# Hybrid decoder layer with a top-2 mixture of experts: experts 24 to 31 are worked off with the fuller ones first

## The chip, the cores and the metric

The kernel is one launch on one core of a Trainium2 chip. The metric is the device time of that core in microseconds (us), from the first to the last instruction and what the runtime puts around it; lower is better. All data is float32 in HBM. One execution of each kernel is profiled; its rows are quoted below.

## The reference, cut to what matters

```
x (1, 256, 2048); per layer (there is one):
h   = rmsnorm(x);  p = h @ w_in                 # 2048 x 6,164 columns, cut into heads
mix = concat(conv(p), gated_linear_attention(p), forgetting_attention(p))
x   = x + mix @ w_out
t   = rmsnorm(x)
group      = argmax of 4 group logits of t       # top-1 group, weight = its softmax value
two experts = top 2 of the 8 expert logits inside that group, weights = softmax over the two
y[t] = sum over the two experts e of weight * (silu(t @ w_gate[e]) * (t @ w_up[e])) @ w_down[e]
out  = rmsnorm(x + y)
```

There are 32 experts (4 groups of 8). Each has w_gate and w_up of 2048 x 512 and w_down of 512 x 2048, so 12.58 MB of weights in float32. 256 tokens with two experts each are 512 assignments. The reference's router, run on the given inputs, gives these token counts for experts 0 to 31:

```
 0- 7:  3  7  2 11 12 28  3 16
 8-15:  6 38 13 51 35  7 12 24
16-23:  8  5  0  2  2  3  0  2
24-31: 29 14 14 11 42 30 32 50
```

Experts 18 and 22 get no token. Five experts get more than 32: numbers 9, 11, 12, 28 and 31. None gets more than 64.

## The kernel before, in words

The first part (until about 398 us) is dense: the input projection, the three mixers and the output projection. Its last step computes the router's logits (L1545).

**Router and tables (L1070 to L1150).** VectorE picks group and experts and writes a 0/1 matrix `mask` (token by expert). TensorE turns it into ranks and counts with small products into bank 1 (L1566 to L1571, semaphore `rank_done`). VectorE makes from the counts the number of blocks of each expert (`per_expert` column 1; a block holds up to 64 tokens, and experts 0 to 2 always get one) and whether it is loaded at all (column 2), and raises `blocks_counted`. TensorE multiplies these by the strictly triangular matrix `before` (L1654), which gives each expert the number of blocks and loads ahead of it. VectorE compares these with the block numbers (`passed`, `current`, L1123 to L1129, `passed_made`), and TensorE sums over the experts (L1657 to L1664): row 0, the sum of `passed`, is the number of the block's expert, rows 1 and 2 are its first block and its load. VectorE copies the sums, cuts expert numbers at 31 (L1139), derives offsets and the width flag, converts to integers and raises `tables_made` (L1150). `step` and `link` are helpers that make an engine wait for the instruction just issued; instructions without them only queue. After the tables' products TensorE runs `keep_warm(12)`, 24 records of dummy matmuls (L1256), before it looks at `tables_made`.

**The blocks (L1679 on TensorE, L1211 on VectorE, L764 on ScalarE).** Each engine loops over the blocks, 30 here, one for each expert with a token. A block is *wide* if it has more than 32 tokens, else *narrow*; every engine has code for both. For one block TensorE does: gate and up products over the first half of the 2048 inputs (`half(0)`, L1603), the same over the second half (`half(1)`, L1603), the gather of the next block's rows (L1584), transposes (L1624, L1593, L1701), the down products (L1636), and eight scatter products (L1648), which VectorE adds to `y` (L1235). After the last block there is a dummy gather (block 30), the final rmsnorm (L786, L1239, L1244) and the output's DMAs (L496).

**The weights.** SyncE issues the weights in order of the blocks. An expert's load is three parts of 4.19 MB, each of two DMAs: the first halves of gate and up (into two alternating homes, one of them `hT` and `arena`), the second halves (`wbuf` 1), and down (`wbuf` 2). Part by part it waits until the buffer is free: second halves of the next load once `half(1)` of the present block is done (`gu_done`), down once its down products are done, and the first halves of the load after next once `half(0)` is done (`gu_half`). Experts 0 and 1 come first whatever the tables say: all of expert 0 and the first halves of expert 1 are issued before the tables exist (L464 to L470), and the first halves of expert 2 are issued when `half(0)` of block 0 is done (L474, L475). Nothing else uses the big DMA queue there.

Of the kernel before, what the change touches and what calls it, by code (L numbers as in the profile page):

```python
# [26 lines left out]
I32 = mybir.dt.int32  # L27
U32 = mybir.dt.uint32
ALU = mybir.AluOpType
# [3 lines left out]
P = 128  # L33
# [4 lines left out]
def hybrid_layer(nc, x, norm1_g, w_in, conv_w, conv_b, conv_ln_g, conv_ln_b, gla_w2, gla_b2, gla_norm_g,  # L38
# [3 lines left out]
    TT = T // P  # L42
# [14 lines left out]
    NE = NG * EPG  # L57
# [3 lines left out]
    NARROW, WIDE = 32, 64  # L61
    PER_EXPERT = T // WIDE
    MAX_BLOCKS = NE + 2 * T // WIDE
# [25 lines left out]
    with ExitStack() as ctx:  # L89
# [20 lines left out]
        before = sb("before", [P, P])  # L110
        ones = sb("ones", [P, P])
# [3 lines left out]
        count = sb("count", [P, T])  # L115
# [98 lines left out]
        bank = [ctx.enter_context(nc.psum_tensor(f"bank{n}", [P, 512], F32)) for n in range(8)]  # L214
# [143 lines left out]
        def rcarve(n):  # L358
            ra[0] += n
            return rt[:, ra[0] - n:ra[0]]  # L360
# [28 lines left out]

        marks = rcarve(PER_EXPERT)[0:NE]  # L390
# [3 lines left out]
        current = rcarve(MAX_BLOCKS + 1)[0:NE]  # L394
# [10 lines left out]
        B_WIDE = B_TOKENS + MB  # L405
        N_BLOCKS, N_LOADS = B_WIDE + MB, B_WIDE + MB + 1
# [94 lines left out]
        def _(pool):  # L501
# [67 lines left out]
            pool.wait_ge(w_free[(ALL_HALVES - 1) % 3], FRONT_USES[(ALL_HALVES - 1) % 3])  # L569
            nc.gpsimd.memset(glog, -3e38).then_inc(arena_cleared, 1)  # L570
# [223 lines left out]
        def _(dve):  # L794
            links = [0]

            def link(ins):

                links[0] += 1
                ins.then_inc(dve_link, 1)  # L800
                dve.wait_ge(dve_link, links[0])
# [311 lines left out]
            link(V.memset(per_expert[:, 0:1], 1.0))  # L1113
# [13 lines left out]
            link(V.tensor_scalar(current, count[0:NE, 0:MB], bank[1][0:NE, 2 * NE + 2:2 * NE + 3], None,  # L1127
                                 ALU.is_ge))
            V.tensor_tensor(current, current, passed[:, 0:MB], ALU.subtract).then_inc(passed_made, 1)  # L1129

            for t in range(TT):
# [7 lines left out]
            link(V.tensor_scalar(tables_f[:, B_EXPERT:B_EXPERT + MB], tables_f[:, B_EXPERT:B_EXPERT + MB], float(NE - 1),  # L1139
                                 None, ALU.min))  # L1140
# [108 lines left out]
        def _(pe):  # L1249
# [309 lines left out]
            for t in range(TT):  # L1559
# [11 lines left out]
               stop=True).then_inc(rank_done, 1)  # L1571
# [82 lines left out]
            mm(bank[1][0:NE, 2 * NE + 2:2 * NE + 4], before[0:NE, 0:NE], per_expert[:, 1:3], start=True,  # L1654
               stop=True).then_inc(blocks_summed, 1)
            pe.wait_ge(passed_made, 1)
            for i in range(3):  # L1657
                mm(bank[1][0:1, P + i * NT:P + (i + 1) * NT], per_expert[:, i:i + 1], passed, start=True, stop=True)
# [3 lines left out]
            ins = mm(bank[1][0:1, P + 3 * NT + 2:P + 3 * NT + 2 + MB], per_expert[:, 3:4], current, start=True,  # L1662
# [66 lines left out]
```

## Time and profile before

| | us |
|---|---|
| median of 3 runs | 1310.25 (1307.95 to 1311.93) |
| the profiled execution's own time | 1310.37 |
| its span | 1308.3 |
| TensorE matmul busy | 1087.2 (83%) |
| TensorE weight load busy | 632.7 (48%) |
| VectorE busy | 488.4 (37%) |
| ScalarE busy | 285.0 (22%) |
| GpSimd busy | 25.1 (2%) |
| chain that ended last: TensorE / DMA / VectorE | 51% / 39% / 4% |
| mean granted TensorE clock | 0.905 |

The busy share of TensorE counts pipelined matmuls with modelled ends, so 83% does not say that the engine is the bound. The chain follows the last instruction back through what released it. 448.73 MB are moved in all, a mean of 343 GB/s.

### The profile page before, as it was taken

How to read it: one execution, taken by the hardware profiler on the slowest of the kernel's cores; microseconds unless marked ns; L12 is line 12 of the kernel's file. 1: busy time of each engine (PE TensorE's matmuls, PEld its weight loads, DVE VectorE, ACT ScalarE, POOL GpSimd, SP SyncE). 2: the span in 40 equal slices, each digit the busy share in tenths (PEclk: the TensorE clock that was granted, in tenths of full speed). 3: DMA queues.
4: the chain of work that ended last, by engine and by line, in shares of the span. 5: the costliest groups of instructions: out<-in, count | busy, mean ns of one | idle time of the engine just before them, and what ended most of it. 6: DMA issues, size and time to landing. Idle time of an engine off the chain costs nothing.

```text
span 1308.3 us, 21578 instructions
## 1 busy us (share of the span) xinstructions
PE 1087.2 (83%) x8154; PEld 632.7 (48%) x8155; DVE 488.4 (37%) x848; ACT 285.0 (22%) x350; POOL 25.1 (2%) x49
## 2 busy tenths in 40 slices
PE   9999999999998787767688888767677777679785
PEld 8999888868876332323233333333233333233332
DVE  5543399995534222322222222322222222322223
ACT  5333365345412111100011111100000111011012
POOL 1202020000000000000000000000000000000000
PEclk9999999999998897887889999877888787889888
DMA  8546533534668699999999999999999999999992
GB/s 322 193 160 182 191 129 131 191 129 164 222 249 361 249 432 427 431 427 431 426 431 426 431 426 431 427 431 429 429 429 428 430 428 430 428 429 428 430 428 122
DMA packets 59354, 448.73 MB, mean 343 GB/s; under 512 B 4094, under 2 KB 4224, under 8 KB 35648
## 3 DMA queue, kind: packets, MB, share of 16 engines
q1 hardware_dynamic: 58320, 446.71, 82.7%
q0 software_dynamic: 720, 0.60, 0.5%
q10 hardware_dynamic: 288, 1.06, 0.2%
q8 instruction: 19, 0.31, 0.1%
q14 instruction: 7, 0.06, 0.0%
HBM read 446.25 MB, written 2.10 MB: 343 GB/s over the span
## 4 chain that ended last, share of the span: by engine, by line
PE 51%; DMA 39%; DVE 4%; issue 3%; ACT 1%; SPq 1%; DVEq 0%; ACTq 0%
DMA wbuf<-in_ffn_w_up 35%; PE bank L1603 17%; PE bank L1286 8%; PE bank L1404 7%; PE bank L1363 5%; PE bank L1636 3%; DMA arena<-in_ffn_w_up 2%; PE bank L1584 2%; PE bank L1335 2%; DMA wbuf<-in_ffn_w_down 2%; PE bank L1648 2%; DVE w_split L829 1%; PE bank L1312 1%; SPq L423 1%; PE bank L1593 1%
## 5 line engine op out<-in xcount | busy, mean ns | idle before, releaser
L1603 PE MATMUL bank<-wbuf,arena 128*32 128x256 f32 (+1 forms) x2656 | 257.2, 523 | 122.3 <-DMA wbuf<-in_ffn_w_up 108.0
L1603 PEld LDWEIGHTS bank<-wbuf,arena 128*32 128x32 f32 (+1 forms) x2656 | 114.3, 146 | 268.2 <-DMA wbuf<-in_ffn_w_up 127.0
L1235 DVE TENSOR_TENSOR y<-bank,y 128x512 f32<-128x512 f32 x240 | 146.2, 680 | 136.4 <-PE bank L1648 136.4
L1187 DVE TENSOR_TENSOR arena<-bank,arena 128x128 f32<-128x128 f32 (+1 forms) x30 | 9.4, 313 | 501.8 <-ACT arena L749 501.8
L829 DVE TENSOR_TENSOR w_split<-wbuf,w_split 128x4096 fp32r<-128x4096 f32 x29 | 128.2, 4421 | 78.6 <-ACT w_split L600 78.6
L600 ACT ACTIVATE w_split<-wbuf 128x4096 fp32r<-128x4096 f32 x29 | 105.2, 3628 | 148.3 <-DMA wbuf<-in_w_in 120.8
L744 ACT ACTIVATE arena<-bank 128x256 f32<-128x256 f32 (+1 forms) x30 | 12.6, 419 | 558.2 <-PE bank L1603 558.2
L1636 PE MATMUL bank<-wbuf,arena 128*32 128x512 f32 (+1 forms) x960 | 126.9, 595 | 1.7 <-DMA wbuf<-in_ffn_w_down 1.7
L1603 PE MATMUL bank<-hT,arena 128*32 128x256 f32 (+1 forms) x432 | 88.4, 519 | 39.6 <-DMA arena<-in_ffn_w_up 27.2
L1648 PE MATMUL bank<-arena 32*128 32x512 f32 (+1 forms) x480 | 93.4, 615 | 26.6 <-ACT arena L754 26.6
L1603 PE MATMUL bank<-arena 128*32 128x256 f32 (+1 forms) x432 | 88.4, 519 | 0.0
L1603 PEld LDWEIGHTS bank<-hT,arena 128*32 128x32 f32 (+1 forms) x432 | 35.0, 143 | 94.1 <-issue 52.0
L1648 PEld LDWEIGHTS bank<-arena 32*128 32x128 f32 (+1 forms) x480 | 35.5, 184 | 86.7 <-issue 68.9
L1363 PE MATMUL bank<-w_split,x_hi 128*128 128x512 f32 x320 | 77.1, 393 | 0.0
L1286 PE MATMUL bank<-x_hi,w_split 128*128 128x256 f32 x576 | 75.6, 283 | 0.5 <-DVE arena L846 0.5
L1286 PEld LDWEIGHTS bank<-x_hi,w_split 128*128 128x128 f32 x576 | 71.9, 192 | 0.7 <-DVE arena L846 0.7
L1636 PEld LDWEIGHTS bank<-wbuf,arena 128*32 128x32 f32 (+1 forms) x960 | 34.6, 114 | 72.3 <-issue 66.6
L1584 PE MATMUL bank<-mixT,arena 128*32 128x512 f32 (+1 forms) x496 | 67.6, 594 | 0.0
L1363 PEld LDWEIGHTS bank<-w_split,x_hi 128*128 128x128 f32 x320 | 59.4, 188 | 13.5 <-issue 1.1
L754 ACT ACTIVATE arena<-bank 128x512 f32<-128x512 f32 x35 | 20.4, 596 | 155.5 <-PE bank L1636 155.5
L1404 PE MATMUL bank<-w_split,mix_hi 128*128 128x512 f32 x192 | 47.4, 392 | 0.0
L874 DVE SCALAR_TENSOR_TENSOR arena<-arena,tapT 128x255 f32<-128x255 f32 (+29 forms) x120 | 46.3, 463 | 0.0
(318 smaller groups left out, 987.3 us busy)
## 6 DMA issues: line engine op xcount, KB each, us to landing
wbuf<-in_ffn_w_down SPq DMA_DIRECT2D x60, 2048.0 KB, 21.7
wbuf<-in_ffn_w_gate SPq DMA_DIRECT2D x45, 2048.0 KB, 18.4
wbuf<-in_ffn_w_up SPq DMA_DIRECT2D x45, 2048.0 KB, 22.9
wbuf<-in_w_in SPq DMA_DIRECT2D x21, 2048.0 KB, 7.5
hT<-in_ffn_w_gate SPq DMA_DIRECT2D x15, 2048.0 KB, 26.9
arena<-in_ffn_w_up SPq DMA_DIRECT2D x15, 2048.0 KB, 31.3
wbuf<-in_w_out SPq DMA_DIRECT2D x8, 2048.0 KB, 7.9
y<-in_x SPq DMA_DIRECT2D x4, 1024.0 KB, 8.6
```

The costliest lines, as they stand in the source:

```text
L600: nc.scalar.activation(w_split[:, j % 3, 1, :], wbuf[:, j % 3, 0, :], ACT.Copy).then_inc(w_hi_made, 1)
L829: V.tensor_tensor(w_split[:, j % 3, 0, :], wbuf[:, j % 3, 0, :], w_split[:, j % 3, 1, :].bitcast(F32), ALU.subtract).then_inc(w_lo_made, 1)
L874: V.scalar_tensor_tensor(conv_y[:, a + s:b], conv_u[:, a:b - s], w, conv_y[:, a + s:b], ALU.mult, ALU.add).then_inc(tap, 1)
L1235: V.tensor_tensor(cols, bank[SCATTER_BANK[s]][:, :], cols, ALU.add).then_inc(y_added, 1)
L1286: ins = mm(dst, w_part[:, b, w_half, at_k:at_k + P], x_part[:, 8 * half + k, :], start=(half == 0 and p == 0 and k == 0), stop=(half == 1 ...
L1335: ins = mm(bank[4 + c][:, 0:T], w_part[:, 1, w_half, at_k:at_k + P], x_part[:, 8 + k, :], start=False, stop=(p == 2 and k == 7), skip_grou ...
L1363: ins = mm(bank[n % 3][:, :], x_part[:, 8 * half + k, t * P:(t + 1) * P], w_split[:, j % 3, w_half, k * COLS:(k + 1) * COLS], start=(half ...
L1404: ins = mm(bank[OUT_BANK[n]][:, :], part, w_split[:, j % 3, 0 if p == 2 else 1, k % 8 * COLS:(k % 8 + 1) * COLS], start=(first and p == 0 ...
L1584: ins = mm(bank[7 * g][S * j:S * (j + 1), :], sel[:, t, 0:S], h2[:, t, g, j], start=(t == 0), stop=(t == TT - 1), skip_group_check=True)
L1603: ins = mm(bank[4][S * j:S * (j + 1), 0:width], xTe[:, kk * S:(kk + 1) * S], weights[j // (J // 2)][:, a:a + width], start=(kk == 0), stop ...
L1636: ins = mm(bank[6 + g][S * j:S * (j + 1), :], hTe[:, q * S:(q + 1) * S], wbuf[:, 2, q // 2, a:a + COLS], start=(q == 0), stop=(q == QF - 1 ...
L1648: mm(bank[SCATTER_BANK[s]][:, :], selwT[rows, t * P:(t + 1) * P], o_sb[rows, c % groups * COLS:(c % groups + 1) * COLS], start=True, stop= ...
```

## The change

Three things change.

1. **An order matrix.** The triangular matrix in L1654 is replaced by `order` (32 x 32), made from the counts: expert i stands ahead of expert j if key(j) + bias(i, j) > key(i) + 0.25, where the key is 1 for at most 32 tokens and 0 for more. The bias, made once by GpSimd, is 5 or -5 where i or j is below 24, which keeps the order of the numbers there, and 0.5 or 0 between experts 24 to 31, which breaks ties by number. Experts 0 to 23 keep their places; of 24 to 31 those with more than 32 tokens come first. TensorE sends the counts also as a row to 32 partitions (two more products ahead of `rank_done`).
2. **Expert numbers by a product.** As the number of passed experts is no longer the expert's number, row 0 of the tables becomes a product of the numbers 0 to 31 (`ids`) with `current`, which therefore gets 32 more columns for the loads. The `memset` of ones and the cut at 31 go.
3. **GpSimd** makes `ids` and the bias in seven instructions, each waited for, ahead of the `memset` that raises `arena_cleared`, which VectorE waits for before it reads the logits (L1068).

With the counts above the order of the last eight blocks (numbers 22 to 29) goes from 24, 25, 26, 27, 28, 29, 30, 31 to 28, 31, 24, 25, 26, 27, 29, 30. The blocks with more than 32 tokens are then numbers 9, 11, 12, 22 and 23 instead of 9, 11, 12, 26 and 29 (counted over the 30 blocks from 0; experts 18 and 22 are left out, and in both kernels experts 9, 11 and 12 are blocks 9, 11 and 12).

```diff
--- before.py
+++ after.py
@@ -60,6 +60,7 @@
     HALF = KD // 2 * COLS
     NARROW, WIDE = 32, 64
     PER_EXPERT = T // WIDE
+    SORTED = 24
     MAX_BLOCKS = NE + 2 * T // WIDE
     SCATTER = [(t, c) for t in range(TT) for c in (0, 2, 1, 3)]
     SCATTER_BANK = [1, 2, 3, 0, 5, 6, 7, 1]
@@ -387,11 +388,18 @@
         comb = rcarve(TT * NE)
         rank = rcarve(TT * NE)
 
+
+
+        before_bias = rcarve(NE)[0:NE]
+        order = rcarve(NE)[0:NE]
+        order_from = rcarve(1)[0:NE]
+        ids = rcarve(1)[0:NE]
+        ids_i = rcarve(1)[0:NE].bitcast(I32)
         marks = rcarve(PER_EXPERT)[0:NE]
         per_expert = rcarve(4)[0:NE]
         upto = rcarve(2)[0:NE]
         passed = rcarve(MAX_BLOCKS + 1 + NE)[0:NE]
-        current = rcarve(MAX_BLOCKS + 1)[0:NE]
+        current = rcarve(MAX_BLOCKS + 1 + NE)[0:NE]
         MB = MAX_BLOCKS + 1
         NT = MB + NE
         SIZE = 3 * NT + 3 * MB + 2
@@ -403,6 +411,7 @@
         B_OFF = 3 * NT
         B_TOKENS = B_OFF + MB
         B_WIDE = B_TOKENS + MB
+        COUNT_ROW = P + SIZE
         N_BLOCKS, N_LOADS = B_WIDE + MB, B_WIDE + MB + 1
         assert ra[0] <= 1600
 
@@ -567,6 +576,16 @@
             nc.gpsimd.memset(bias_q[96:96 + FH, :].bitcast(F32), 1.0).then_inc(bias_begun, 1)
 
             pool.wait_ge(w_free[(ALL_HALVES - 1) % 3], FRONT_USES[(ALL_HALVES - 1) % 3])
+            step(nc.gpsimd.iota(ids_i, pattern=[[0, 1]], base=0, channel_multiplier=1))
+            step(nc.gpsimd.tensor_copy(ids, ids_i))
+            step(nc.gpsimd.memset(before_bias, 0.5))
+            step(nc.gpsimd.memset(before_bias[0:SORTED, :], 5.0))
+            step(nc.gpsimd.affine_select(out=before_bias, in_=before_bias, compare_op=ALU.is_gt, fill=0.0, base=0,
+                                         pattern=[[1, NE]], channel_multiplier=-1))
+            step(nc.gpsimd.affine_select(out=before_bias[0:SORTED, :], in_=before_bias[0:SORTED, :], compare_op=ALU.is_gt, fill=-5.0,
+                                         base=0, pattern=[[1, NE]], channel_multiplier=-1))
+            step(nc.gpsimd.affine_select(out=before_bias[:, 0:SORTED], in_=before_bias[:, 0:SORTED], compare_op=ALU.is_ge, fill=-5.0,
+                                         base=SORTED - 1, pattern=[[0, SORTED]], channel_multiplier=-1))
             nc.gpsimd.memset(glog, -3e38).then_inc(arena_cleared, 1)
 
 
@@ -1110,7 +1129,10 @@
 
             link(V.tensor_scalar(marks, count[0:NE, 0:PER_EXPERT], float(WIDE), bank[1][0:NE, 2 * NE:2 * NE + 1],
                                  ALU.mult, ALU.is_lt))
-            link(V.memset(per_expert[:, 0:1], 1.0))
+            V.tensor_scalar(order_from, bank[1][0:NE, 2 * NE:2 * NE + 1], float(NARROW), 0.25, ALU.is_le, ALU.add)
+            link(V.scalar_tensor_tensor(order, bank[1][0:NE, COUNT_ROW:COUNT_ROW + NE], float(NARROW), before_bias, ALU.is_le,
+                                        ALU.add))
+            link(V.tensor_scalar(order, order, order_from, None, ALU.is_gt))
             V.tensor_copy(per_expert[:, 3:4], bank[1][0:NE, 2 * NE:2 * NE + 1])
             link(V.tensor_reduce(per_expert[:, 1:2], marks, AX_X, ALU.add))
             link(V.tensor_tensor(per_expert[:, 1:2], per_expert[:, 1:2], before[0:NE, 3:4], ALU.max))
@@ -1124,9 +1146,10 @@
             V.tensor_scalar(passed[:, 0:MB], count[0:NE, 0:MB], upto[:, 0:1], None, ALU.is_ge)
             link(V.tensor_scalar(passed[:, MB:NT], count[0:NE, 0:NE], upto[:, 1:2], None, ALU.is_ge))
 
-            link(V.tensor_scalar(current, count[0:NE, 0:MB], bank[1][0:NE, 2 * NE + 2:2 * NE + 3], None,
+            V.tensor_scalar(current[:, 0:MB], count[0:NE, 0:MB], bank[1][0:NE, 2 * NE + 2:2 * NE + 3], None, ALU.is_ge)
+            link(V.tensor_scalar(current[:, MB:NT], count[0:NE, 0:NE], bank[1][0:NE, 2 * NE + 3:2 * NE + 4], None,
                                  ALU.is_ge))
-            V.tensor_tensor(current, current, passed[:, 0:MB], ALU.subtract).then_inc(passed_made, 1)
+            V.tensor_tensor(current, current, passed, ALU.subtract).then_inc(passed_made, 1)
 
             for t in range(TT):
                 ins = V.tensor_scalar(sel[:, t, :], count[:, 0:WIDE], rank[:, t * NE:t * NE + 1], None, ALU.is_equal)
@@ -1136,8 +1159,6 @@
             V.tensor_copy(tables_f[:, B_TOKENS:B_TOKENS + MB],
                           bank[1][0:1, P + 3 * NT + 2:P + 3 * NT + 2 + MB])
             link(V.tensor_copy(tables_f[:, 0:3 * NT], bank[1][0:1, P:P + 3 * NT]))
-            link(V.tensor_scalar(tables_f[:, B_EXPERT:B_EXPERT + MB], tables_f[:, B_EXPERT:B_EXPERT + MB], float(NE - 1),
-                                 None, ALU.min))
             link(V.tensor_tensor(tables_f[:, B_OFF:B_OFF + MB], count[0:1, 0:MB],
                                  tables_f[:, B_START:B_START + MB], ALU.subtract))
             link(V.tensor_scalar(tables_f[:, B_OFF:B_OFF + MB], tables_f[:, B_OFF:B_OFF + MB],
@@ -1568,7 +1589,11 @@
             mm(bank[1][:, NE:2 * NE], ones[:, :], mask[:, 0:NE], start=False, stop=True)
             mm(bank[1][0:NE, 2 * NE:2 * NE + 1], mask[:, 0:NE], ones[:, 0:1], start=True, stop=False)
             mm(bank[1][0:NE, 2 * NE:2 * NE + 1], mask[:, NE:2 * NE], ones[:, 0:1], start=False,
-               stop=True).then_inc(rank_done, 1)
+               stop=True)
+            for t in range(TT):
+                ins = mm(bank[1][0:NE, COUNT_ROW:COUNT_ROW + NE], ones[:, 0:NE], mask[:, t * NE:(t + 1) * NE],
+                         start=(t == 0), stop=(t == TT - 1))
+            ins.then_inc(rank_done, 1)
 
             def gather(n, S):
                 pe.wait_ge(sel_made, n + 1)
@@ -1651,15 +1676,16 @@
 
 
             pe.wait_ge(blocks_counted, 1)
-            mm(bank[1][0:NE, 2 * NE + 2:2 * NE + 4], before[0:NE, 0:NE], per_expert[:, 1:3], start=True,
+            mm(bank[1][0:NE, 2 * NE + 2:2 * NE + 4], order, per_expert[:, 1:3], start=True,
                stop=True).then_inc(blocks_summed, 1)
             pe.wait_ge(passed_made, 1)
             for i in range(3):
-                mm(bank[1][0:1, P + i * NT:P + (i + 1) * NT], per_expert[:, i:i + 1], passed, start=True, stop=True)
+                mm(bank[1][0:1, P + i * NT:P + (i + 1) * NT], per_expert[:, i:i + 1] if i else ids, passed if i else current,
+                   start=True, stop=True)
             for i in range(1, 3):
                 mm(bank[1][0:1, P + 3 * NT + i - 1:P + 3 * NT + i], per_expert[:, i:i + 1], ones[0:NE, 0:1],
                    start=True, stop=True)
-            ins = mm(bank[1][0:1, P + 3 * NT + 2:P + 3 * NT + 2 + MB], per_expert[:, 3:4], current, start=True,
+            ins = mm(bank[1][0:1, P + 3 * NT + 2:P + 3 * NT + 2 + MB], per_expert[:, 3:4], current[:, 0:MB], start=True,
                      stop=True)
             ins.then_inc(tables_summed, 1)
             keep_warm(12)
```

## Rows read from the trace of the kernel before

**Rows 1.** The page, 40 equal slices of 32.7 us: GB/s moved.

```profile
GB/s 322 193 160 182 191 129 131 191 129 164 222 249 361 249 432 427 431 427 431 426 431 426 431 426 431 427 431 429 429 429 428 430 428 430 428 429 428 430 428 122
```

**Rows 2.** Chain of waits in order of time: start us, us, engine, line, count.

```profile
426.65 4.82 issue
...
735.87 15.65 PE bank L1603 x64
...
771.42 13.95 PE bank L1603 x64
...
802.78 7.15 PE bank L1603 x128
...
832.25 5.24 PE bank L1603 x64
...
1037.59 6.66 PE bank L1603 x64
...
1242.97 6.32 PE bank L1603 x64
```

**Rows 3.** Timeline, a narrow block before a narrow one: start us, us, engine, line.

```profile
1096.26 6.29 PE L1603 MATMUL bank<-wbuf,arena 128*32 128x256 f32 x64 [3.73 <-DMA wbuf<-in_ffn_w_up]
...
1105.89 3.64 PE L1636 MATMUL bank<-wbuf,arena 128*32 128x512 f32 x32
...
1110.34 3.00 PE L1648 MATMUL bank<-arena 32*128 32x512 f32 x16 [0.81 <-ACT arena L754]
```

**Rows 4.** Timeline, the last block, expert 31, wide.

```profile
1273.63 7.04 PE L1603 MATMUL bank<-wbuf,arena 128*64 128x512 f32 x32
...
1284.21 7.09 PE L1636 MATMUL bank<-wbuf,arena 128*64 128x512 f32 x32
...
1292.57 3.70 PE L1648 MATMUL bank<-arena 64*128 64x512 f32 x16 [1.27 <-ACT arena L754]
```

**Rows 5.** Windows: stretch, length, busy us of five engines, TensorE clock, DMA share, GB/s.

```profile
417.00:422.00 5.00, 5.00 (x29) 4.86 (x25) 3.50 (x21) 0.00 (x0) 0.00 (x0) 0.50 0.90 383
...
432.00:437.00 5.00, 5.00 (x64) 2.40 (x60) 0.00 (x0) 0.00 (x0) 0.00 (x0) 0.60 0.00 0
...
753.00:786.00 33.00, 29.38 (x144) 11.03 (x144) 7.81 (x16) 4.51 (x8) 0.00 (x0) 1.00 1.01 429
...
1280.50:1281.00 0.50, 0.50 (x6) 0.16 (x8) 0.00 (x0) 0.29 (x1) 0.00 (x0) 1.00 0.08 33
```

**Rows 6.** Timeline of SyncE's DMA issues: start us, us, queue, line.

```profile
437.43 0.33 SPq L453 DMA_DIRECT2D wbuf<-in_ffn_w_gate  x1
```

**Rows 7.** Timeline, router and tables.

```profile
407.08 0.42 DVE L1071 SCALAR_TENSOR_TENSOR arena<-bank,stat,br 128x36 f32<-128x36 f32 x2 [0.86 <-PE bank L1560]
...
412.89 0.39 PE L1568 MATMUL bank<-arena,ones 128*128 128x32 f32 x2
...
413.68 0.21 DVE L1111 TENSOR_SCALAR arena<-count,bank 32x4 f32<-32x4 f32 x1
413.94 0.06 DVE L1113 MEMSET arena<- 32x1 f32 x1
414.04 0.15 DVE L1114 COPY arena<-bank 32x1 f32<-32x1 f32 x1
...
415.20 0.23 DVE L1124 TENSOR_SCALAR arena<-count,arena 32x41 f32<-32x41 f32 x1
415.35 0.22 DVE L1125 TENSOR_SCALAR arena<-count,arena 32x32 f32<-32x32 f32 x1
...
417.17 5.41 PE L1256 MATMUL bank<-ident 128*128 128x128 f32 x24
...
418.94 0.33 DVE L1150 CAST arena<-arena 1x344 int32<-1x344 f32 x1
```

**Rows 8.** Timeline of GpSimd.

```profile
1.23 0.29 POOL L511 TENSOR_SCALAR_AFFINE_SELECT ident<-ident 128x128 f32<-128x128 f32 x1 [0.24 <-POOL ident L510]
...
397.89 0.12 POOL L570 MEMSET arena<- 128x16 f32 x1 [226.65 <-PE bank L1404]
```

## The prediction of the time, made before the changed kernel ran

> **What bounds the kernel now.** The page's slices come first. From the fifteenth slice (about 458 us) on, the load stands at 426 to 432 GB/s in every slice but the last [rows 1]: the expert part runs at the pace of the weights. The chain of waits in order of time says the same: half(1) of narrow blocks starts when the second halves of gate and up land, at 832.25 for block 14 and at 1242.97 for block 28 [rows 2]. That is 410.72 us over 14 loads, 29.34 us for each 12.58 MB, on which wide block 26, in between, leaves no mark. So until block 28 TensorE's work is covered, and what a block costs there is free. Two places are not covered.
>
> The first is the end. The queue is empty by 1281 us (98 GB/s just before, then 8% share) [rows 5], and what follows is TensorE, ScalarE and VectorE alone. The last block is expert 31, which is wide: half(1) from 1273.63, down from 1284.21 for 7.09 us, scatter from 1292.57 [rows 4], and then 15.7 us to the end of the span at 1308.3. It is 11.6 us from the last weights to the scatter.
>
> The second is the router. From 432 to 437 us nothing moves (0 GB/s) [rows 5], because the next issue waits for half(0) of block 0 and comes at 437.43 [rows 6]. Every us that the tables come later moves that issue, and the whole stream behind it, by the same us.
>
> **The end, step by step.** The changed kernel has the same 30 loads and the same bytes, so the stream is as long. Its last block is expert 30 with 32 tokens, narrow, and the one before it, expert 29, is narrow too. I take its course from block 23's kind, a narrow block ahead of a narrow one: half(1) at 1096.26 for 6.29, down at 1105.89, scatter at 1110.34 [rows 3]. So after half(1) ends it is 3.34 us to down and 7.79 us to the scatter; the gather of the block after it is there in both, since the dummy one at the end is narrow as well.
>
> When do the last second halves land? One load after block 28's: 1242.97 + 29.34 = 1272.31. Down's 4.19 MB take a third of 29.34, 9.78 us, so they are there at 1282.1 by this reckoning and at 1281 by the window in which the queue runs empty [rows 5]; the second halves then landed between 1271.2 and 1272.3. I take 1272.3. How long does half(1) last? 5.24 us in block 14, 6.66 in block 21, 6.29 and 6.32 in two others [rows 2, 3]; the middle of 5.24 and 6.66 is 5.95. Down then starts at 1272.3 + 5.95 + 3.34 = 1281.6, when its first half is surely there and its second half by 1282.1, needed only 1.9 us into it (half of 3.64): no wait for weights. The scatter starts at 1272.3 + 5.95 + 7.79 = 1286.0. Before it was 1292.57 [rows 4]. The gain is 6.5 us; with 6.66 for half(1) it is 5.8, with 5.24 and the landing at 1271.2 it is 8.3. From the scatter on both have eight products and eight additions to y, then the norm and the output: 15.7 us, unchanged.
>
> Why is half(1) not shorter? In the last block before, TensorE came out of half(0) without a pause and did half(1) of 32 records, each 512 wide, in 7.04 us [rows 4]. A narrow block waits for its weights first (3.73 us in the row of block 23's kind [rows 3]) and part of its half(1) runs at the lower clock. The Trainium skill, "TensorE: Matmul & The Clock Gate", section "HAM oscillation — how this bites in real kernels", says that a wait for DMA lets TensorE fall back to the lower clock, so that the next matmuls start cold each time. That speaks against this change; block 13, which did not wait, took 7.15 us for both halves [rows 2], 3.6 for one, so a half(1) wholly at the lower clock would take about 7.2 and the gain by the rule would be 5.3 us, against 6.5 by the rows. The trace agrees with the rule in part: 5.24 to 6.66 lies between 3.6 and 7.2.
>
> **The middle.** Two wide blocks now stand in a row at 22 and 23. Blocks 11 and 12 are such a pair: from half(0) of 11 to that of 12 it is 35.55 us, from 12 to 13 31.36 [rows 2], 8.2 us more than two loads. In just this stretch (753 to 786) the queue stays full, 429 GB/s and a share of 1.01 [rows 5], and block 14 is on the grid again at 832.25. The six narrow blocks behind the new pair give the delay back. Cost nothing; if the cover is gone, see the rivals. Blocks 26 and 29 become narrow, which changes nothing for 26.
>
> **The router, step by step.** All on the path to the gather.
> - TensorE: two more products of 32 columns ahead of rank_done. A like pair of records took 0.39 us [rows 7], the next one starts before it ends. Between 0.2 and 0.8 for two; I take 0.3.
> - VectorE before blocks_counted: one more instruction that is only queued, two with a wait, one memset with a wait less. A queued one costs the 0.15 us from L1124 to L1125, a waited one 0.26 (L1111 to L1113), the memset 0.10 (L1113 to L1114) [rows 7]. 0.15 + 2 x 0.26 - 0.10 = 0.57. As small ones queue closer, I take 0.45.
> - VectorE before passed_made: one more queued comparison, 0.15, and 32 columns more in the subtraction, estimated below 0.05: 0.18.
> - TensorE's tables: as many products of as many columns, zero. The loss of the cut at 31 comes after, when TensorE does 24 dummy records from 417.17 for 5.41 us, until 422.58, while the tables are ready at 419.27 (418.94 + 0.33) [rows 7]: its 0.2 us lie under them and are worth nothing.
> - GpSimd: seven small instructions before arena_cleared. A select over 128 x 128, sixteen times the elements of these or more, took 0.29 us, and its start came 0.24 us after the wait [rows 8]: at most 7 x 0.53 = 3.7 us, from 397.89 to 401.6. VectorE needs it at 407.08 [rows 7]. Hidden, with 5.5 us to spare; beyond that it would cost its whole excess.
>
> Together 0.3 + 0.45 + 0.18 = 0.93 us later; between 0.4 and 2. What follows the tables' products moves with them: dummy records, gather, and a pause of 4.82 us ahead of half(0) of block 0 in which TensorE waits for nothing that the profile shows [rows 2]. The Trainium skill, "Runtime: NRT & Kernel Launch", section "Instruction fetch mechanics", says that a taken branch out of the pages at hand forces a fetch of instructions before the engine goes on. The trace fits a pause at the entry of the loop; more instructions ahead of it could move it either way, which is in the range and not in the sum.
>
> **The sum.** 1310.37 - 6.5 + 0.9 = 1304.8 for the profiled execution, which lies 0.12 above the median of the runs; against that median it is 1304.7, 0.4% less.
>
> **The rivals.**
> - *Front costs more (1306.4 to 1310), 18%.* The order of pauses at the loop's entry changes, or another one like the 4.82 us appears, or the waited instructions cost double. One more such pause gives 1304.7 + 4.8 = 1309.5. For it: this stretch is all latency and every us counts. Against: no instruction inside the loop changes.
> - *Front costs less, 8%.* The dummy records run at a granted clock of 0.50 [rows 5]. Were it 1.00, they would take 2.7 instead of 5.4, the tables would still be ready just before them (419.27 + 0.7 = 420.0 against 420.8), and the gain is 2.7: 1302. Against: the pauses of TensorE before them get longer, not shorter.
> - *The stream runs dry behind the new pair, 5%, slower.* Place: SyncE issues the second halves of block 24 only when half(1) of block 23 is done. It decides from the point where that is later than the last landing of what is queued. It costs up to the 8.2 us by which the pair outlasts its loads: 1304.7 + 8.2 = 1312.9. Against: blocks 11 and 12 did the same with a full queue.
> - *The order stays as it was, 2%.* The comparison leaves 31 last; only the router's cost is left: 1310.25 + 0.9 = 1311.2, no measurable change.
> - Forecast, 67%: 1304.7, in itself 1302.9 to 1306.3.
>
> **Range and chances.** About 0.3% (3.9 us) can be told from no change, so faster means below 1306.3. The front that costs more begins there, and the three runs of before spread over 4 us, so a part of the forecast's weight falls beyond. Faster 0.77, same 0.18, slower 0.05. The range is 1301.5 to 1308.5: down to the case of the cheap front, up to most of the dear one.
>
> **What would show it.** In the changed trace the last block's records are 256 wide and narrow, half(1) starts on landing weights near 1273.2 and the scatter near 1287; wide blocks are 22 and 23, with a DMA share of 1.0 around them; passed_made comes 0.9 us later, and so do the issue after half(0) of block 0 (near 438.4) and the landing of block 14's second halves (near 833.2). The prediction is wrong if the queue shows a gap behind block 23, if the issue at 437.43 moves by more than 2 us, or if the scatter comes more than 17 us before the end.

## The result and the profile after

The changed kernel takes 1302.54 us (median of 6 runs, 1300.87 to 1304.76), the kernel before 1310.32 us (6 runs). The ratio is 0.9947, 95% interval 0.9937 to 0.9957, so it is 5.6 to 8.3 us (0.4 to 0.6%) faster. The forecast was 1304.7 us, 5.6 us less. The profiled execution took 1303.06 us with a span of 1301.3 us.

The last block first. Timeline of the changed kernel, start us, us, engine, line (L1628 is L1603 of before, L1661 is L1636, L1673 is L1648):

```profile
1241.93 5.82 PE L1628 MATMUL bank<-wbuf,arena 128*32 128x256 f32 x64 [4.45 <-DMA wbuf<-in_ffn_w_up]
...
1271.23 6.52 PE L1628 MATMUL bank<-wbuf,arena 128*32 128x256 f32 x64 [3.50 <-DMA wbuf<-in_ffn_w_up]
...
1281.09 3.64 PE L1661 MATMUL bank<-wbuf,arena 128*32 128x512 f32 x32
...
1285.54 3.00 PE L1673 MATMUL bank<-arena 32*128 32x512 f32 x16 [0.81 <-ACT arena L773]
```

These answer [rows 4]. The block is narrow (128x256, 32 columns of tokens), waits for its second halves until 1271.23 and starts its scatter at 1285.54, against 1292.57 before: 7.0 us, which is the whole difference of the spans (1308.3 to 1301.3). Of the 7.0 us, 1.3 come from ahead of the blocks, as the issue of expert 2's first halves comes that much earlier (below). The times of the two profiled executions differ by 7.3 us: what the runtime puts around the span is 2.0 to 2.1 us in every run of the kernel before and 1.7 to 1.9 in every run that has the added instructions, with the old order too. Why is open. The last second halves land 29.30 us after those of block 28 at 1241.93.

The pair of wide blocks, now numbers 22 and 23. Chain of waits, and below it windows (stretch, length, busy us of PE, PEld, DVE, ACT, POOL, TensorE clock, DMA share, GB/s), both of the changed kernel:

```profile
831.18 6.44 PE bank L1628 x64
...
1058.51 15.65 PE bank L1628 x64
...
1093.88 13.95 PE bank L1628 x64
...
1125.39 7.15 PE bank L1628 x128
...
1153.89 5.39 PE bank L1628 x64
```

```profile
1066.00:1099.00 33.00, 29.55 (x141) 11.18 (x138) 7.80 (x16) 4.53 (x8) 0.00 (x0) 1.00 1.01 429
1099.00:1132.00 33.00, 29.73 (x240) 12.66 (x240) 7.25 (x15) 4.15 (x7) 0.00 (x0) 1.00 1.01 428
```

The pair takes 35.4 and 31.5 us, as blocks 11 and 12 did [rows 2], and the queue stays full. Block 14's second halves land at 831.18 and block 25's at 1153.89, that is 11 x 29.34: not a tenth of a us was lost behind the pair.

The router. Timeline of the changed kernel, which answers [rows 6 to 8]:

```profile
397.69 0.80 SPq L432 DMA_DIRECT2D wbuf<-in_ffn_w_down  x2
397.74 0.12 POOL L579 IOTA arena<- 32x1 int32 x1 [226.68 <-PE bank L1425]
...
399.47 0.12 POOL L589 MEMSET arena<- 128x16 f32 x1
...
413.20 0.29 PE L1594 MATMUL bank<-arena,ones 128*32 128x32 f32 x4
...
414.00 0.17 DVE L1133 SCALAR_TENSOR_TENSOR arena<-bank,arena 32x32 f32<-32x32 f32 x1
414.20 0.23 DVE L1135 TENSOR_SCALAR arena<-arena 32x32 f32<-32x32 f32 x1
...
417.66 4.20 PE L1277 MATMUL bank<-ident 128*128 128x128 f32 x24
...
419.22 0.33 DVE L1171 CAST arena<-arena 1x344 int32<-1x344 f32 x1
...
436.09 0.33 SPq L462 DMA_DIRECT2D wbuf<-in_ffn_w_gate  x1
```

The new products and VectorE instructions stand where they should, and the dummy records start 0.5 us later than before (417.66 against 417.17 [rows 7]). Yet the first halves of expert 2 are issued at 436.09, and not after 437.43 [rows 6]. The dummy records took 4.20 us instead of 5.41.

### The profile page after: what moved, and what is told of

Read it like the earlier page. It is cut to its first block, busy times and chain, and to the rows that moved or that the text cites. A ratio compares the mean times of both kernels' runs of the same rounds, so it can differ in the third digit from the quotient of the medians.

```text
span 1301.3 us, 21597 instructions
## 1 busy us (share of the span) xinstructions
PE 1077.5 (83%) x8158; PEld 631.2 (49%) x8159; DVE 488.9 (38%) x850; ACT 284.9 (22%) x350; POOL 26.2 (2%) x56
## 4 chain that ended last, share of the span: by engine, by line
PE 52%; DMA 38%; DVE 4%; issue 3%; ACT 2%; SPq 1%; DVEq 0%; ACTq 0%
DMA wbuf<-in_ffn_w_up 33%; PE bank L1628 16%; PE bank L1307 8%; PE bank L1425 7%; PE bank L1384 5%; PE bank L1661 4%; DMA arena<-in_ffn_w_up 3%; PE bank L1673 2%; PE bank L1609 2%; PE bank L1356 2%; DMA wbuf<-in_ffn_w_down 2%; DVE w_split L848 1%; PE bank L1333 1%; SPq L432 1%; PE bank L1618 1%
## 5 line engine op out<-in xcount | busy, mean ns | idle before, releaser
L1628 PE MATMUL bank<-wbuf,arena 128*32 128x256 f32 (+1 forms) x2656 | 249.7, 510 | 127.7 <-DMA wbuf<-in_ffn_w_up 111.6
L1628 PEld LDWEIGHTS bank<-wbuf,arena 128*32 128x32 f32 (+1 forms) x2656 | 113.9, 142 | 266.8 <-DMA wbuf<-in_ffn_w_up 129.9
L1661 PE MATMUL bank<-wbuf,arena 128*32 128x512 f32 (+1 forms) x960 | 126.7, 595 | 0.9 <-DMA wbuf<-in_ffn_w_down 0.9
L1628 PE MATMUL bank<-hT,arena 128*32 128x256 f32 (+1 forms) x432 | 87.3, 518 | 37.1 <-DMA arena<-in_ffn_w_up 26.9
L1673 PE MATMUL bank<-arena 32*128 32x512 f32 (+1 forms) x480 | 93.4, 615 | 26.6 <-ACT arena L773 26.6
L1628 PE MATMUL bank<-arena 128*32 128x256 f32 (+1 forms) x432 | 87.2, 517 | 0.0
L1628 PEld LDWEIGHTS bank<-hT,arena 128*32 128x32 f32 (+1 forms) x432 | 34.5, 143 | 91.2 <-issue 49.2
L1673 PEld LDWEIGHTS bank<-arena 32*128 32x128 f32 (+1 forms) x480 | 35.6, 184 | 86.7 <-issue 68.9
L1661 PEld LDWEIGHTS bank<-wbuf,arena 128*32 128x32 f32 (+1 forms) x960 | 34.6, 114 | 71.1 <-issue 66.4
## 6 DMA issues: line engine op xcount, KB each, us to landing
hT<-in_ffn_w_gate SPq DMA_DIRECT2D x15, 2048.0 KB, 26.8
```

The lines of the kernel that those rows point to most:

```text
L1628: ins = mm(bank[4][S * j:S * (j + 1), 0:width], xTe[:, kk * S:(kk + 1) * S], weights[j // (J // 2)][:, a:a + width], start=(kk == 0), stop ...
L1661: ins = mm(bank[6 + g][S * j:S * (j + 1), :], hTe[:, q * S:(q + 1) * S], wbuf[:, 2, q // 2, a:a + COLS], start=(q == 0), stop=(q == QF - 1 ...
L1673: mm(bank[SCATTER_BANK[s]][:, :], selwT[rows, t * P:(t + 1) * P], o_sb[rows, c % groups * COLS:(c % groups + 1) * COLS], start=True, stop= ...
```

## The experiments

All ratios are against the kernel before on the same chip, with 95% intervals.

### The changed kernel twice more, and the kernel before once more

No edit; these give further profiles of the router's stretch.

> The changed kernel once more, for a second profile of the router's part. Its time should be 1302.5 us again. Theory A (the router's stretch is about 0.7 us longer in instructions, and what the first profile showed beyond that, an issue of expert 2's first halves 1.3 us earlier than before, came from where the granted clock rose and fell): the times of the tables' products against the last products of the front stay as in the first profile, within 0.1 us, but the length of the 24 dummy records and of half(0) of block 0 can differ by up to 1 us each. Theory B (the changed kernel is faster there by its instructions): both lengths, 4.20 and 8.65 us, come back.

> The changed kernel a third time, beside the kernel with late dummy records: 1301.7 to 1302.5 us. Its pause ahead of half(0) of block 0 was 4.90 us twice. Theory F (the pause is 4.8 or 2.1 us according to whether the instructions of the loop are fetched after the front of the tables' part or already beneath it, which differs between executions): it may be either. Theory G (it belongs to the kernel): 4.90 again.

> The kernel before once more, for a second profile of the router's part. Its time is 1308.5 to 1310.3 us. Theory A (the instructions that the change adds cost 0.66 us up to the dummy records in the profiles, and the rest of the difference there is the granted clock and the pause ahead of half(0) of block 0, which vary from kernel to kernel and execution to execution): the distance from SyncE's issue of down 0 to the dummy records is 19.4 us again, but the lengths of dummy records, pause and half(0) differ from the 5.34, 4.82 and 9.34 us of the first profile by up to 1 us each. Theory B (they belong to the program): they come back within 0.1 us.

Measured: 0.9944 (0.9932 to 0.9957, median 1301.71) and 0.9941 (0.9928 to 0.9955, median 1300.91) for the changed kernel, 1.0000 (0.9991 to 1.0009, median 1309.42) for the kernel before. The runs beside the changed kernel's third profile came out 0.8 us below the range that was expected for them. Chains of waits, first the kernel before once more, then the changed kernel's second and third profile:

```profile
417.32 5.42 PE bank L1256 x24
...
426.83 4.35 issue
431.18 9.68 PE bank L1603 x128
```

```profile
417.86 4.16 PE bank L1277 x24
...
426.08 4.90 issue
430.99 8.66 PE bank L1628 x128
...
1271.17 4.96 PE bank L1628 x64
...
1283.91 1.15 PE bank L1673 x8
```

```profile
417.82 5.42 PE bank L1277 x24
...
427.30 2.60 issue
429.90 8.80 PE bank L1628 x128
...
1270.17 5.06 PE bank L1628 x64
...
1283.03 1.15 PE bank L1673 x8
```

Counted from SyncE's issue of down of expert 0 (397.6 to 398.1 in these eight), the stretch goes like this; the last two columns are the two profiles of the kernel with the wide experts last (below), and the last line is what the weights' stream sees:

| us | before | before again | changed | again | third | old order | wide last | again |
|---|---|---|---|---|---|---|---|---|
| to the dummy records | 19.38 | 19.40 | 20.04 | 20.03 | 20.18 | 20.21 | 20.18 | 19.76 |
| dummy records | 5.34 | 5.42 | 4.13 | 4.16 | 5.42 | 4.62 | 5.42 | 4.50 |
| pause ahead of half(0) | 4.82 | 4.35 | 4.90 | 4.90 | 2.60 | 3.76 | 2.07 | 4.54 |
| half(0) and half(1) of block 0 | 9.34 | 9.68 | 8.65 | 8.66 | 8.80 | 9.47 | 8.80 | 9.04 |
| to the issue of expert 2's first halves | 39.57 | 39.55 | 38.40 | 38.43 | 37.66 | 38.73 | 37.13 | 38.52 |

The added instructions cost 0.4 to 0.8 us up to the dummy records, 0.6 to 0.8 in the changed kernel. The second profile gave back the lengths of the first within a tenth, as theory B had it; the third did not: the same kernel shows 4.16 and 5.42 us for the same 24 records, and 4.90 and 2.60 us for the same pause. So they are not fixed by the kernel, as theories A and F say, though the records differ by more than the 1 us that A allowed; B and G fall with the third profile.

All six profiles with the added instructions in this table have a shorter whole (37.1 to 38.7) than the two of before (39.6). That does not make it a property of the instructions: of the kernels below, the one with fewer dummy records has 38.8, the one with all experts from 3 on sorted 38.9, and the one with late dummy matmuls 40.4, longer than before. And two profiles say little of the kernel before: the two have spans of 1308.3 and 1308.5 us, while its other runs go down to 1305.5.

Most of the spread has one visible companion. The small packets of an instruction queue (q8; one is 33 GB/s in a window of 0.5 us, one of another such queue, q14, is 16) can be seen in windows. Here the changed kernel, the one with the wide experts last, and the second profile of the one with later tables (below), then the chain of the last:

```profile
427.50:428.00 0.50, 0.00 (x0) 0.00 (x0) 0.00 (x0) 0.00 (x0) 0.00 (x0) 0.50 0.16 33
```

```profile
423.00:423.50 0.50, 0.50 (x3) 0.32 (x2) 0.00 (x0) 0.00 (x0) 0.00 (x0) 0.50 0.17 33
```

```profile
431.50:432.00 0.50, 0.00 (x0) 0.00 (x0) 0.00 (x0) 0.00 (x0) 0.00 (x0) 0.50 0.26 66
```

```profile
429.58 4.74 issue
434.31 9.01 PE bank L1630 x128
```

In all 14 profiles on record it goes together. In 12 of them the last q8 packet ahead of half(0) moves in the pause or at its start (427.95 in the first, 431.75 in the last of these), and half(0) follows 2.5 to 3.2 us later; the pause is then 2.60 to 5.08 us. In the other two it had moved long before (423.05 and 425.4), and the pause is 2.07 and 2.06 us, like the 1.6 to 2.4 that TensorE stands ahead of half(0) of later blocks in the changed kernel's chain. This is a correlation: no run moved the packet on purpose, the trace does not say whose instructions it carries, and what sets its time is open.

### The old order with all new instructions

```diff
-            mm(bank[1][0:NE, 2 * NE + 2:2 * NE + 4], order, per_expert[:, 1:3], start=True,
+            mm(bank[1][0:NE, 2 * NE + 2:2 * NE + 4], before[0:NE, 0:NE], per_expert[:, 1:3], start=True,
```

> The changed kernel with all its new instructions, but the product that makes the places takes the old triangular matrix, so the order of the experts is that of the kernel before. It tells the end from the router. If the whole gain is the narrow last block (theory A): the router's added instructions are left, 0.7 to 0.9 us, so 1310.3 + 0.8 = 1311.1 us, less up to 2 us if the clock is as in the profile of the changed kernel. Rival B, the router's part became faster by itself: 1309.0, which is 1.3 below before. The scatter of the last block starts about 21.3 us after the second halves' landing one load after that of block 28, as before.

Measured: 0.9999 (0.9991 to 1.0008), median 1308.45 against 1308.48. Its chain of waits at the end:

```profile
1242.37 6.30 PE bank L1628 x64
...
1291.96 1.15 PE bank L1673 x4
```

The scatter is 20.25 us behind the landing that is due at 1242.37 + 29.34, as in the kernel before (20.26). So without the new order nothing is gained: the whole gain is the order. The router's part as a whole costs between -1.2 and +1.0 us. Theory B's 1.3 us less falls just outside; the +0.8 of A and the +0.9 of the forecast lie inside, and so does nothing at all. Of the spans alone the medians differ by +0.25 us (1306.65 against 1306.4); outside the span it is 0.3 us less.

### The wide experts last

```diff
-            V.tensor_scalar(order_from, ..., float(NARROW), 0.25, ALU.is_le, ALU.add)
+            V.tensor_scalar(order_from, ..., float(NARROW), 0.25, ALU.is_gt, ALU.add)
-            link(V.scalar_tensor_tensor(order, ..., float(NARROW), before_bias, ALU.is_le, ALU.add))
+            link(V.scalar_tensor_tensor(order, ..., float(NARROW), before_bias, ALU.is_gt, ALU.add))
```

> The changed kernel with the comparison turned round: of experts 24 to 31 those with more than 32 tokens come last, so the last two blocks, 28 and 29, are wide (experts 28 and 31). Theory A (what counts is when TensorE gets free of the last blocks; a wide block ahead of a wide one takes 35.55 us against 29.34 of its load): half(0) of the last block starts at 1233 + 35.6 = 1268.6 instead of 1265.0, so the end comes 3.6 us later than in the kernel before, 1313.9 us, or 1312.6 with the router's part as in the changed kernel's profile. Rival C (only the width of the very last block counts): the same time as with the old order, 1309 to 1311.

> The kernel with the wide experts last, once more, for its profile. It has instruction for instruction the changed kernel's layout, yet its pause ahead of half(0) of block 0 was 2.07 us against 4.90, with the first instruction packets at 423.0 us instead of 427.5. Theory F (it differs between executions): 4.8 us or 2.1 us, either is possible, and the packets' time goes with it. Theory G (fixed by kernel and data): 2.07 again, packets at 423.0.

Measured: 1.0036 (1.0024 to 1.0048), median 1312.91 us; the single further run took 1312.5. Chain of waits of the first:

```profile
1232.54 15.59 PE bank L1628 x64
...
1267.88 13.96 PE bank L1628 x64
...
1293.73 1.15 PE bank L1673 x4
```

Half(0) of the last block starts 35.3 us after that of block 28 (35.55 were reckoned), which itself starts 1.7 us after its first halves have landed. By the medians the end is 4.5 us later than with the old order, where only the last block is wide (1308.45). Rival C falls: it is not the last block alone, but when TensorE is free of the last ones. The forecast's 3.6 us is near, but it is made of two parts that it did not name. Counted from the issue of expert 2's first halves (435.15 and 436.65), half(0) of the last block starts 5.0 us later than with the old order, and 1.7 of these come back, as half(0) and half(1) take 13.96 us instead of 15.65; the scatter is 3.3 us later.

### All experts from 3 on sorted

```diff
-    SORTED = 24
+    SORTED = 3
```

> The changed kernel, but all experts from 3 on are sorted, not only those from 24 on: blocks 3 to 7 are the five wide ones in a row (experts 9, 11, 12, 28, 31), the last block is expert 30 as in the changed kernel. The pair costs nothing because the queue holds enough. Five in a row are 4 x 6.2 + 2.0 = 26.8 us longer than their loads. Theory D (the queue holds at most about 11 us ahead, so it runs dry behind the second or third of them): the DMA share falls below 1.0 in blocks 5 to 8, and the time is 10 to 16 us more than that of the changed kernel, 1312 to 1319 us. Rival E (the stream makes good whatever the blocks' order, as the mean work of TensorE is below the load): 1302.5 us.

Measured: 1.0039 (1.0028 to 1.0051), median 1313.81 us, about 12.4 us above the changed kernel by the ratios. Windows of this run in the stretch of the five wide blocks:

```profile
540.00:550.00 10.00, 10.00 (x50) 3.50 (x48) 0.00 (x0) 0.00 (x0) 0.00 (x0) 1.00 1.01 429
...
560.00:570.00 10.00, 8.72 (x42) 3.24 (x38) 2.79 (x7) 2.57 (x4) 0.00 (x0) 1.00 0.91 360
...
590.00:600.00 10.00, 8.52 (x43) 3.41 (x42) 2.60 (x6) 1.71 (x5) 0.00 (x0) 1.00 0.75 320
...
630.00:640.00 10.00, 7.06 (x34) 2.63 (x32) 4.76 (x8) 2.57 (x4) 0.00 (x0) 1.00 0.75 292
```

Half(0) of the wide blocks starts at 502.7, 538.3, 572.0, 605.8 and 639.5, that of the narrow one behind them at 671.0. So the five take 168.3 us against 146.7 for five loads, 21.6 us more and not the 26.8 of the expectation: the first takes 35.6, the next three only 33.7 to 33.8. The queue is full in the first, begins to run short at the end of the second (360 GB/s from 560 to 570 us instead of 429, which is worth 1.6 us), and falls to 0.75 in ten us of the third and of the fourth. With 12.4 us lost, some 9 of the 21.6 were covered, so theory D has the mechanism right, with both of its terms too large (26.8 and 11) and the onset one block late. That is the rival of the forecast that was put at 5%, and this is where it sets in: the second wide block is covered but for its last ten us, and from the third on most of the excess is lost. The changed kernel has two in a row, at numbers 22 and 23. No run moves a pair to another place, so whether the cover is as large everywhere is not shown.

### Tables later by twelve instructions

```diff
             link(V.tensor_scalar(order, order, order_from, None, ALU.is_gt))
+            for _ in range(12):
+                link(V.tensor_scalar(marks, marks, 1.0, None, ALU.mult))
```

> The changed kernel with twelve more small waited instructions of VectorE ahead of blocks_counted (they multiply the marks by one). One takes 0.18 to 0.26 us, so the tables come 2.2 to 3.1 us later. Theory A (the router's latency goes through to the end one to one, as nothing is moved until half(0) of block 0 is done): 1304.4 to 1305.2, about 2.5 above the changed kernel. Rival C (dummy records, clock and pause take it up): less than 1 us above it, below 1303.2.

> The kernel with tables about 2.7 us later, once more, for its profile: its pause was 2.06 us, with instruction packets at 425.0, before the last products ahead of the pause. Theory F (the fetch depends on the execution): 4.8 or 2.1. Theory G: 2.06 again; the pause is then a sink for a delay of the tables.

Measured: 0.9967 (0.9955 to 0.9979), median 1304.25; by the ratios 3.0 us above the changed kernel (0.9944), with intervals that just overlap; the median lies 0.15 below theory A's range. In its two profiles the tables' products start 2.35 us later than in the changed kernel. The pause was 2.06 us in the first and 4.74 in the second, the issue of expert 2's first halves 39.07 and 41.59 us after that of down of expert 0. So in the middle of the runs the router's latency does go through to the end, and the short pause of the first profile had not been a sink for it: the same tables met a long pause in the second. Theory A and F hold.

### Half the dummy records after the tables' products

```diff
             ins.then_inc(tables_summed, 1)
-            keep_warm(12)
+            keep_warm(6)
```

> The changed kernel with half the dummy records after the tables' products (12 instead of 24). Theory A (the gather waits for the dummy records, not for the tables, which are there at 419.55): the records take 2.1 to 2.7 us instead of 4.2, the gather starts 1.4 to 2 us earlier, the time is 1300.5. Rival C (they keep the clock up for gather and half(0)): the gather takes up to 3.6 instead of 1.9 us and half(0) up to 1 us more, and the time is 1302 or more.

Measured: 0.9958 (0.9945 to 0.9972), median 1303.56. Chain of waits:

```profile
417.74 2.86 PE bank L1277 x12
420.60 0.81 issue
421.41 1.97 PE bank L1609 x16
...
425.54 5.08 issue
430.62 9.10 PE bank L1628 x128
```

The records end at 420.60, but the gather starts at 421.41, 1.9 us after the tables (419.55); what TensorE does in the 0.8 us between, the trace doesn't show. From the issue of down of expert 0 it is 23.9 us to the gather, against 24.2 in the changed kernel. Theory A erred there: it had the gather 1.4 to 2 us earlier. Of rival C's mechanism the gather shows nothing (1.97 us against 1.90), but half(0) does in part: from its start to the issue of expert 2's first halves it is 5.7 us (436.34 - 430.62) against 5.3 to 5.4 in the three profiles of the changed kernel. No gain, and possibly a small loss (the interval overlaps that of the changed kernel).

### Dummy matmuls while the second halves are awaited

```diff
+                if S == NARROW:
+                    pe.wait_ge(y_added, 8 * n + 8)
+                    keep_warm(14)
                 for kind in range(2):
                     pe.wait_ge(w_full[1][kind], load * 16 + 16 * (W_LOADS[1][kind] + 1))
```

> The changed kernel, but in narrow blocks TensorE does 28 records of dummy matmuls between half(0) and half(1), where it waits for the second halves of gate and up (3.5 us in the last block). Theory A (the last block's half(1) took 6.52 us only because the granted clock had fallen in that wait): it takes 3.7 us, down starts 2.8 us earlier at 1278.3, but its second part then waits for weights until 1281, so the scatter starts 1.8 us earlier and the time is 1300.2. Rival C (the clock falls before or in spite of them, or the dummies run slow and end after the landing): half(1) takes 5 us or more, or starts up to 3 us late; 1302 to 1305.

The second version has the same two lines under `pe.If(n > 20)`.

> The changed kernel with the 28 dummy records between half(0) and half(1) only in narrow blocks after number 20. In the run with them in all narrow blocks half(1) of the last block took 3.66 us, and the second part of down became the last wait: it landed 9.74 us after the second halves, and the scatter began 2.74 after that. Theory A (they cost only where the queue is empty, in block 0): the stream is as in the changed kernel, the last second halves land near 1271.2, the scatter starts at 1271.2 + 9.74 + 2.74 = 1283.7, and the time is 0.2 to 1.8 us below the changed kernel, middle 1.0. Rival C (the branch or the dummies make the blocks behind a wide one late enough to delay an issue): the time is that of the changed kernel or more.

Measured: 0.9962 (0.9949 to 0.9976, median 1304.00), and for the late ones 0.9947 (0.9934 to 0.9961, median 1302.37), with the changed kernel at 1300.91 beside it. Timeline of the second version's last block:

```profile
1268.28 3.39 PE L1277 MATMUL bank<-ident 128*128 128x128 f32 x28
1272.83 3.66 PE L1628 MATMUL bank<-wbuf,arena 128*32 128x256 f32 x64 [1.16 <-DMA wbuf<-in_ffn_w_up]
...
1282.59 1.92 PE L1665 MATMUL bank<-wbuf,arena 128*32 128x512 f32 x16 [0.85 <-DMA wbuf<-in_ffn_w_down]
...
1285.32 3.00 PE L1677 MATMUL bank<-arena 32*128 32x512 f32 x16 [0.81 <-ACT arena L773]
```

Windows of half(1) of the last block, in the changed kernel and in the first version (the clock is third from the end):

```profile
1271.00:1272.00 1.00, 0.77 (x8) 0.40 (x12) 0.00 (x0) 0.00 (x0) 0.00 (x0) 0.50 1.04 442
```

```profile
1271.00:1276.00 5.00, 3.82 (x64) 2.47 (x66) 0.00 (x0) 0.00 (x0) 0.00 (x0) 1.00 0.99 423
```

The mechanism is as expected: the granted clock is 1.00 instead of 0.50 there, half(1) takes 3.66 us, and then the second part of down is the last wait. From the last second halves to the scatter it is 12.49 us, against 14.31, 12.74 and 12.86 in the three profiles of the changed kernel, 0.3 to 1.8 less. In the first version the stream lost more than that in block 0, where the queue is empty: the second halves of expert 1 are issued at 442.93 instead of 439.71. In the second version the stream itself is as in the changed kernel: from the issue of expert 2's first halves (438.20) to the last second halves it is 834.6 us, against 834.9 to 835.1. But that issue came 40.4 us after down of expert 0, later than in any profile of the table above, with 5.42, 4.62 and 9.52 us for dummy records, pause and first products; whether the added branch has a part in that, one profile can't tell. The median is 1.5 us above the changed kernel's and not 1.0 below, with intervals that overlap. So neither forecast of a gain was borne out, and no version here beats the changed kernel.

## Why the prediction came out as it did

The total came within the range, and the mechanism of the gain, a narrow last block, is shown. The router's part, the smaller term, was not borne out, and the signs that hang on it came out the other way.

- **Weights bound the expert part, only router and end are bare.** Held. The old order alone takes the gain away, twelve more instructions in the router cost 3.0 us at the end, and landings keep the pitch of 29.34 us in the changed kernel.
- **The end, 6.5 us.** Held within its spread. Forecast: from the last second halves to the scatter 5.95 + 7.79 = 13.74 us. The three profiles show 14.31, 12.74 and 12.86, with half(1) at 6.52, 4.96 and 5.06; against 20.3 before, 6.0 to 7.5 us. The times give 6.7 us (1301.71 against 1308.45 for the old order on one chip). Down waited for no weights in the first profile; in the other two one weight load of it came 0.14 us late at most, waiting for its second part, and down still took 3.62 us. The clock's part is shown: with dummy matmuls in the wait the same 64 records took 3.66 us instead of 4.96 to 6.52. The prediction weighed it against the Trainium skill, "TensorE: Matmul & The Clock Gate", section "HAM oscillation — how this bites in real kernels", by which a wait for DMA lets TensorE fall back to the lower clock. The trace agrees in kind (0.50 at the start of half(1)), but none of the three half(1) takes the 7.2 us that it would wholly at the lower clock, and the last part of down caps what a warm engine can give back at 1.8 us.
- **The middle, nothing.** Held for the pair. Wide blocks would have cost from the end of the second in a row on, and most from the third, in a cluster at numbers 3 to 7.
- **The router's instructions, 0.93 us.** The parts were near: TensorE from the first rank product to VectorE's first use 0.15 more (said 0.3), VectorE ahead of blocks_counted 0.44 (0.45) and ahead of passed_made 0.19 (0.18), together 0.78; GpSimd done at 399.6 (said 401.6 at most). The tables' products took 0.1 less, which leaves 0.66 to the dummy records.
- **The router's stretch as a whole.** This step was not borne out. The sum let everything behind the tables' products move with them unchanged. Forecast were an issue of expert 2's first halves near 438.4 and block 14's second halves near 833.2; they came at 436.09 and 831.18, 1.3 and 1.1 us earlier than before and not 0.9 later. Dummy records, pause and first products differ by 1.3, 2.8 and 1.0 us between executions of like code, so a term of 0.9 us can't be read from one profile. The runs with the old order give 0.0 us (-1.2 to +1.0), which neither shows the +0.9 nor excludes it. In the third profile of the changed kernel the issue came at 435.30, over 2 us from 437.43. That was named as a sign of a wrong prediction, and the spread of one kernel reaches it. The cheap front, given 8%, came in part: the clock rose in the middle of the dummy records, which took 4.20 us, between the 5.41 of before and the 2.7 of that rival.
- **The total.** 6.5 - 0.9 = 5.6 forecast, 7.8, 6.8 and 8.0 between the medians of the three comparisons, 1.2 to 2.4 more. About half a us of that is the end, which came out better than its middle, and 0.3 the time outside the span, which the sum did not have. The rest is of the size of the 0.9 that did not show, and of the scatter between comparisons. None of these cancel each other; all lie on the fast side, within the range of 1301.5 to 1308.5.

Open: what sets the time of the instruction packet that goes with the pause ahead of half(0), and why the time outside the span is 0.3 us shorter. The Trainium skill, "Runtime: NRT & Kernel Launch", section "Instruction fetch mechanics", says that a taken branch out of the pages at hand forces a fetch before execution can go on. The packets of the 14 profiles are in keeping with that, with half(0) 2.5 to 3.2 us behind the packet in 12 of them; no run shows it as the cause.

## What to carry to other kernels

Where the weights' stream bounds a chain of uneven blocks, only the blocks behind the last landing count: put the cheapest there, and reckon the gain as the difference of the work between the last landing and the end. A cluster of dear blocks elsewhere is free as long as its excess over the stream stays within what the queue holds (here 8.2 us were covered, and of 21.6 us about 9); compare the two before sorting all of them to one place. Small edits in a latency-bound stretch between clock changes can't be priced to a us by adding up instructions, nor read from one profile of each kernel; compare the times of a version with the same instructions and the old behaviour.

## What the runs showed of the hardware that was not expected

The pause of TensorE ahead of the loop's first products has no fixed length: 4.90, 4.90 and 2.60 us in three executions of one kernel, 2.07 and 4.54 of another, 2.06 and 4.74 of a third. In all 14 profiles it ends either 2.5 to 3.2 us after a packet of the instruction queue q8 or, where that packet came long before, 2.06 or 2.07 us after it began. And the 64 records of half(1) take 4.96 to 6.52 us in the same block of the changed kernel, according to when the granted clock rises; with TensorE kept busy before them they take 3.66.
